# Zero-padded 128-row products and a moved carried-state product in a hybrid mLSTM / Mamba-2 step

### Which function is being tuned?

```python
y = jnp.einsum('btsgr,bsgrp->btgrp', wts, xc)                                       # decay products
y = y + jnp.einsum('btgn,bgrpn->btgrp', Cc, hs) * jnp.exp(acum)[..., None]          # carried-state product
to_end = jnp.exp(acum[:, -1:] - acum) * dtc
hs = jnp.exp(acum[:, -1])[..., None, None] * hs + jnp.einsum('bsgr,bsgrp,bsgn->bgrpn', to_end, xc, Bc)   # state update
```

### What does the change do?

The operands of the 96-row products become 128 rows high; the last 32 rows are set to zero once and the products run over all 128 rows. In the Mamba-2 layer the carried-state product of pairs 1 to 3 moves from the odd slot to the slot before, between the decay products and the fold of the pair before; pair 0's stays. GpSimd issues the load of `b_sT` ahead of the wait for the `b_s` buffer and the load of `b_s`, which stood first.

```diff
-            a_k3 = sb("a_k3", [3 * TS, P], F32R, st)
+            a_k3 = sb("a_k3", [P, P], F32R, st)
-            a_vm = sb("a_vm", [3 * TS, NB, A_DV], F32R, st)
+            a_vm = sb("a_vm", [P, NB, A_DV], F32R, st)
-            b_x3 = sb("b_x3", [3 * TS, P], F32R, st)
+            b_x3 = sb("b_x3", [P, P], F32R, st)
-            b_bm = sb("b_bm", [3 * TS, NB, P], F32R, st)
+            b_bm = sb("b_bm", [P, NB, P], F32R, st)
...
+            def b_carried(u, k):
+
+                wait(pe, b_spr, u.times(4).plus(max(k - 1, 0)))
+                wait(pe, b_sT_in, u.times(4).plus(k + 1).times(16))
+                for b in range(NB):
+                    g = b % 4
+                    m = mm(ps[TS * g:TS * (g + 1), M3, P:2 * P], b_cm_of[b], b_sT[:, b, :], b < 4, b >= 4)
+                m.then_inc(b_yraw, 1)
...
                     mm(ps[:, M1, 0:T], b_sel[:, 1, :], b_nac2[:]).then_inc(b_rowsr, 1)
-                    wait(pe, b_cmr, u.plus(1))
-                    wait(pe, b_spr, u.times(4).plus(k))
-                    wait(pe, b_sT_in, u.times(4).plus(k + 1).times(16))
-                    for b in range(NB):
-                        g = b % 4
-                        m = mm(ps[TS * g:TS * (g + 1), M3, P:2 * P], b_cm_of[b], b_sT[:, b, :], b < 4, b >= 4)
-                    m.then_inc(b_yraw, 1)
+                    if j == 1:
+                        wait(pe, b_cmr, u.plus(1))
+                        b_carried(u, 0)
...
                         mm(ps[rows, M2, TP:T], b_xdt[:, 2, hc], b_dec[:, e, TP + P:SC], False, False)
+                    if k < 3:
+                        b_carried(u, k + 1)
                     mm(ps[:, M2, TP:T], b_ys, fold[:], False, True).then_inc(b_yst, 1)
...
+            V.memset(a_k3[3 * TS:P, :].bitcast(F32), 0.0)
+            V.memset(a_vm[3 * TS:P, :, :].bitcast(F32), 0.0)
...
+            V.memset(b_x3[3 * TS:P, :].bitcast(F32), 0.0)
+            V.memset(b_bm[3 * TS:P, :, :].bitcast(F32), 0.0)
...
                 if j in (1, 3, 5, 7):
                     k = (j - 1) // 2
                     n = u.times(4).plus(k)
-                    until(b_s_out, n.times(16))
-                    pool.dma_start(b_s[:], d["b_s"][n.value]).then_inc(b_s_in, 16)
                     if not (u.base == B_GROUPS - 1 and k == 3):
                         until(b_yraw, n.plus(1))
                         load_state(n.plus(1))
+                    until(b_s_out, n.times(16))
+                    pool.dma_start(b_s[:], d["b_s"][n.value]).then_inc(b_s_in, 16)
```

More of the change, by code:

```diff
@@ L1808, in a_mix @@
                     until(a_klow, u.plus(1))
-                    G.tensor_tensor(a_vm[:], a_v3[:].bitcast(F32).unsqueeze(1).to_broadcast([3 * TS, NB, A_DV]),
+                    G.tensor_tensor(a_vm[0:3 * TS], a_v3[:].bitcast(F32).unsqueeze(1).to_broadcast([3 * TS, NB, A_DV]),
                                     in_batch[0:3 * TS, :].unsqueeze(2).to_broadcast([3 * TS, NB, A_DV]), ALU.mult).then_inc(a_vmask, 1)
@@ L1921, in b_mix @@
                     until(b_blow, u.plus(1))
-                    G.tensor_tensor(b_bm[:], b_b3[:].bitcast(F32).unsqueeze(1).to_broadcast([3 * TS, NB, P]),
+                    G.tensor_tensor(b_bm[0:3 * TS], b_b3[:].bitcast(F32).unsqueeze(1).to_broadcast([3 * TS, NB, P]),
                                     in_batch[0:3 * TS, :].unsqueeze(2).to_broadcast([3 * TS, NB, P]), ALU.mult).then_inc(b_bmask, 1)
```

### Where does the old version spend its time?

How to read it: one execution, slowest core, us unless ns; L and a number is a source line. 1 busy time by engine, 2 the same in 40 slices (tenths; PEclk the granted TensorE clock), 3 DMA queues, 4 the chain that set the end, 5 groups by cost and what they waited for, 6 DMA issues and landing times.

```text
span 3074.0 us, 63889 instructions
## 1 busy us (share of the span) xinstructions
PE 3038.3 (99%) x23166; PEld 2991.2 (97%) x23166; DVE 2171.0 (71%) x3613; ACT 1459.1 (47%) x2238; POOL 568.6 (18%) x1140
## 2 busy tenths in 40 slices
PE   7999999999999999999999999999999999999998
PEld 7999999999999999999999999999999999999998
DVE  7767667777546776568999788777777764677754
ACT  5443435444434444455555455444554443444443
POOL 2111112111001111112444323234311100011110
PEclk9999999999999999999999999999999999999999
DMA  6455554444454444555565555555444445544454
GB/s 219 159 197 177 181 179 164 164 164 163 155 169 173 164 164 156 170 190 177 207 220 212 214 203 204 194 209 208 163 161 164 164 156 168 177 164 164 153 171 143
DMA packets 92418, 545.94 MB, mean 178 GB/s; under 512 B 11801, under 2 KB 12641, under 8 KB 45169
## 3 DMA queue, kind: packets, MB, share of 16 engines
q1 hardware_dynamic: 73456, 469.34, 44.1%
q0 software_dynamic: 18816, 74.62, 6.6%
HBM read 510.92 MB, written 32.99 MB: 177 GB/s over the span
## 4 chain that ended last, share of the span: by engine, by line
PE 98%; DVE 1%; ACT 0%; DMA 0%; issue 0%; DVEq 0%; SPq 0%; ACTq 0%
PE ps L445 31%; PE ps L447 31%; PE ps L446 30%; PE ps L454 6%; PE ps L475 1%; DVE hn_lo L1201 0%; DMA x<-x_in 0%; DVE x L1735 0%; DVE rstd L1193 0%; DVE w_lo L1172 0%; ACT L797 0%; DVE w_lo L1244 0%; DVE sumsq L1655 0%; DVE a_rows L1282 0%; DVE b_io L1660 0%
## 5 line engine op out<-in xcount | busy, mean ns | idle before, releaser
L445 PE MATMUL ps<-hn_hi,w_hi 128*128 128x288 f32 x4896 | 1462.4, 299 | 16.6 <-DVE hn_lo L1201 9.9
L446 PE MATMUL ps<-hn_lo,w_hi 128*128 128x288 f32 x4896 | 1446.9, 296 | 0.0
L447 PE MATMUL ps<-hn_hi,w_lo 128*128 128x288 f32 x4896 | 1442.2, 295 | 0.0
L1172 DVE TENSOR_TENSOR w_lo<-w_raw,w_hi 128x1024 fp32r<-128x1024 f32 x960 | 1124.4, 1182 | 382.5 <-ACT w_hi L788 286.0
L445 PEld LDWEIGHTS ps<-hn_hi,w_hi 128*128 128x128 f32 x4896 | 920.0, 188 | 26.3 <-issue 21.0
L447 PEld LDWEIGHTS ps<-hn_hi,w_lo 128*128 128x128 f32 x4896 | 924.5, 189 | 0.0
L446 PEld LDWEIGHTS ps<-hn_lo,w_hi 128*128 128x128 f32 x4896 | 922.2, 188 | 1.1
L788 ACT ACTIVATE w_hi<-w_raw 128x1024 fp32r<-128x1024 f32 x480 | 508.1, 1059 | 553.9 <-PE ps L447 516.5
L793 ACT ACTIVATE w_hi<-w_raw 128x1024 fp32r<-128x1024 f32 (+1 forms) x480 | 444.5, 926 | 487.7 <-PE ps L447 474.1
L447 PE MATMUL ps<-act_hi,w_lo 128*128 128x288 f32 x1408 | 417.4, 296 | 0.0
L445 PE MATMUL ps<-act_hi,w_hi 128*128 128x288 f32 x1408 | 416.1, 296 | 0.0
(11 more groups left out here) (296 smaller groups left out, 3193.1 us busy)
## 6 DMA issues: line engine op xcount, KB each, us to landing
w_raw<-wf_up_in SPq DMA_DIRECT2D x176, 1024.0 KB, 4.8
w_raw<-wf_down_in SPq DMA_DIRECT2D x128, 704.0 KB, 4.1
w_raw<-wb_in_in SPq DMA_DIRECT2D x80, 1024.0 KB, 4.9
w_raw<-wa_in_in SPq DMA_DIRECT2D x47, 1024.0 KB, 4.9
w_raw<-wb_out_in SPq DMA_DIRECT2D x32, 1024.0 KB, 5.0
w_raw<-wa_out_in SPq DMA_DIRECT2D x16, 1024.0 KB, 4.9
b_sT<-b_sT_in POOLq DMA_DIRECT2D x32, 512.0 KB, 4.6
b_s<-b_s_in POOLq DMA_DIRECT2D x32, 512.0 KB, 3.9
```

What stands on the lines that cost most here:

```text
L445: nc.tensor.matmul(out, w_hi[:, s, col], hi[:, t, :], start=first and k == 0, stop=False)
L446: nc.tensor.matmul(out, w_hi[:, s, col], lo[:, t, :], start=False, stop=False)
L447: m = nc.tensor.matmul(out, w_lo[:, s, col], hi[:, t, :], start=False, stop=end)
L1172: TT(w_lo[:, s, cols], w_raw[:, s, cols], w_hi[:, s, cols].bitcast(F32), ALU.subtract).then_inc(w_low, 1)
```

### How long did it take before?

| | |
|---|---|
| time, median of 3 runs | 3075.93 us (3074.95 to 3076.3) |
| profiled execution: its time, its span | 3075.63 us, 3074.0 us |
| TensorE matmul busy | 3038.3 us, 99% of the span, 23166 matmuls |
| VectorE, ScalarE, GpSimd busy | 71%, 47%, 18% |
| chain of work that ended last | TensorE 98%, VectorE 1% |
| mean granted TensorE clock | 0.996 of full |
| transfers, issue to landing, median | `b_sT` 4.6 us (3.7 to 7.9), `b_s` 3.9 us, 512 KB each, 32 of each |
| TensorE waits for other engines, in all | 23.4 us, all but 7.8 us of it at the start |

### What was expected?

TensorE was taken to bound the kernel, with 98% of the chain that ended last. Move 2.4 plus rows of zeros 0.5 minus late load 0.4 gave 2.5 us less: 3073.4 us, range 3066 to 3079.

### Faster or slower?

New time over old: 1.0033, so close to no change.

The changed kernel takes 3086.21 us (median of 8 runs, 3081.47 to 3092.64) against 3076.30 us of the kernel before (8 runs, 3074.95 to 3078.51): a ratio of 1.0033 with a 95% interval of 1.0023 to 1.0042, so 10 us or 0.33% slower. Its runs spread over 11 us where those of the kernel before spread over 3.6 us.

The account below looks back on a forecast made before the run.

Parts of the forecast that it names:

- just in time: Pair 1's carried product, needed at 1528.1: load issued at 1523.62 lands 1527.5 to 1528.2; 0.1 us in half of 8 groups, 0.4 us.
- The saving of the move: Carried products behind the decay products spare a change into and out of 32-column tiles: about 0.1 us each, 24 products, 2.4 us.
- the favourable end: Faster side: tile changes vanish wholly (0.2 us x 24), state update's entry costs 0.1 us less in 40 places; 9 us go.
- The rows of zeros: 128 instead of 96 rows in 512-column products on TensorE: 0 to 1 us gained for all 96; memsets fall where TensorE does not wait.
- The slow side: Pair 1's load lands after 7.9 us in all 8 groups, 3.4 us each, 27 us: 3101 us; slower given 0.05.
- the margin of the estimate: Pair 1's carried product: landing of its load at 1527.5 to 1528.2 against the product's start at 1528.1.

### Why was the prediction wrong?

The change moved the carried-state product of pairs 1 to 3 of each group of heads one slot ahead, a slot being one weight chunk's projection of 48 matmuls. The main cause of the 10 us is that `b_sT`, the sample states that this product reads, lands too late for the place to which pair 1's product was moved: its load goes out just behind a weight chunk and lands 6.0 us later. With only that load issued earlier on GpSimd, ahead of the `b_xw` product, and every other engine's program untouched, the kernel took 3078.26 us instead of 3086.21 us, 2.7 us above the kernel before beside it where the changed kernel was 9.9 us above, and the trace has no wait for `b_sT`. With pair 1's product alone back in its old slot it took 3076.60 us, also without such a wait.

- **The load, "just in time", was the step that failed, and in it the landing time.** The prediction saw that pair 1's product would come one projection after pair 0's, put its need 8.1 us after pair 0's product starts and the issue of its load at 3.6 us, and let the load land 3.9 to 4.6 us after the issue, as the medians of the kernel before said: 0.4 us lost in all. Need and issue came out as worked out: in the group of that sum the load was issued 3.6 us after pair 0's product started, and pair 1's product, without its wait of 1.59 us, would have started after 8.1 us. The load took 6.0 us to land. The term was 0.4 us and is 9.8 us in the profiled run. A weight chunk of 1024 KB had gone out 0.2 us ahead of the load; its queue moved 0.94 MB before GpSimd's queue moved a packet. In the one group without a chunk just ahead the load took 3.8 us and nothing waited, and when it was issued 2.0 us ahead of the chunk it took 3.7 us. The trace of the kernel before had this landing: there the load of `b_s` stood in that very place, 0.2 us behind the chunk (1024 KB), and took 7.1 us.

```profile
w_raw<-wb_in_in SPq DMA_DIRECT2D x1, 1024.0 KB, 4.8
b_s<-b_s_in POOLq DMA_DIRECT2D x1, 512.0 KB, 7.1
b_sT<-b_sT_in POOLq DMA_DIRECT2D x1, 512.0 KB, 7.8
```

  The eight loads of `b_s` that go out in slot 1, behind pair 0's product, took 3.9, 7.1, 6.1, 5.9, 4.5, 7.2, 5.1 and 3.9 us; against the 4.5 us that the product leaves, they give an estimate of some 9 us of waits. The median of 3.9 us over all 32 loads of `b_s` hid it. The Trainium skill, "DMA: Bandwidth & Descriptors", section "Queues, rings and completion order", says that a DMA engine takes turns between the queues that have work for it, a whole packet at a time. The trace agrees where the early load went out 0.3 us ahead of a chunk, in one group: from 1798 to 1802 us both queues moved, 0.46 and 0.93 MB, and the two landed after 6.6 and 6.5 us. Why a load 0.2 us behind the chunk gets no turn until the chunk is nearly through, no run here shows.
- **The clock was not in the sum.** Behind three of the seven stalls of 0.4 to 2.0 us the granted clock fell to 0.50, 1.2 GHz instead of 2.4, and the slower matmuls cost another 5.1 us in the profiled run. In the kernel before, and in every run without waits for `b_sT`, the clock inside the groups stays at 1.00. Two stalls of nearly the same length, 1.5 and 1.7 us, had no such drop behind them, and the changed kernel's times spread over 11 us.
- **A second wait was missed entirely.** The decay products now wait for VectorE's decay weights (`b_dec`), which it makes from the decay rows of the slot before, in seven new places, 5.8 us. Two things meet. The carried-state product used to stand between the decay rows and the decay products; without it TensorE comes back after 6.75 us, not 7.52 us (1471.21 to 1478.73 before, 1474.23 to 1480.98 after). And GpSimd, no longer waiting for that product in the slots of the decay rows of pairs 1 to 3, starts its `b_s` product earlier, next to VectorE's splitting of weights. Before, VectorE was done before GpSimd began, and took 1.23 us:

```profile
1704.35 1.23 DVE L1172 TENSOR_TENSOR w_lo<-w_raw,w_hi 128x1024 fp32r<-128x1024 f32 x1 [0.27 <-ACT w_hi L793]
...
1705.80 1.89 POOL L1931 TENSOR_TENSOR b_s<-b_s,b_fade 128x1024 f32<-128x1024 f32 x1
```

  After, GpSimd was 0.24 us ahead, and the same operation took 2.73 us, on which the decay weights and then TensorE waited:

```profile
1713.82 1.90 POOL L1942 TENSOR_TENSOR b_s<-b_s,b_fade 128x1024 f32<-128x1024 f32 x1
...
1714.06 2.73 DVE L1179 TENSOR_TENSOR w_lo<-w_raw,w_hi 128x1024 fp32r<-128x1024 f32 x1 [0.28 <-ACT w_hi L800]
...
1720.53 0.96 PE L454 MATMUL ps<-b_dec,b_xdt 128*64 128x256 f32 x12 [0.93 <-DVE b_dec L1643]
```

  The Trainium skill, "SBUF — State Buffer", section "Who interferes with whom", says that a VectorE instruction with two SBUF inputs and a GpSimd instruction that reads SBUF block each other, the first to start going first. The rows after agree: VectorE's operation takes 1.50 us longer and ends 1.07 us after GpSimd's. In the rows before the two do not overlap, so the other order is not shown. With GpSimd's product put behind the decay weights the waits in the groups vanished. In the kernel with the early load that was worth 5.1 us (3078.26 to 3073.20 us). In the changed kernel as it is the median shows nothing of it (3086.32 us); the profiled executions, the slowest of eight and one at its median, do differ by 6.0 us, and this stays open.
- **The saving of the move was right in kind and too small.** Predicted were 0.1 us for each of 24 moved products, with 0.2 us as the favourable end; the trace shows 0.22 us, since the change from 64-column to 32-column tiles costs no more than the change from 64 columns to full tiles that it replaces. Set free of both waits, by the early load and the later `b_s` product, the changed kernel took 3073.20 us beside 3075.57 us of the kernel before, 0.1% less (interval 0.9981 to 0.9999).
- **The rows of zeros were right.** Alone they gave 3075.29 us beside 3076.22 us (ratio 0.9988 to 1.0006), and a product of 512 columns holds TensorE for 0.23 us with 96 or with 128 rows.
- **The range** (3066 to 3079 us) was drawn around the saving. The slow side was named, as a load that lands late in every group, but priced with the slowest landing of any load (7.9 us, 27 us in all) and given 1 chance in 20, while the margin of the estimate, 0.6 us at best and less than nothing at worst, made a wait in most groups the likely case.

### What carries over to other kernels?

When work moves ahead on a saturated engine, list for each of its inputs when it is issued and what else is in flight then; a landing time is taken from transfers issued beside the same neighbours, not from a median over all. Work that is taken from between a producer and its consumer was also time for the engines in between: compare the new distance with the longest chain there, and look at which operations of GpSimd and VectorE now start side by side. A margin of a few tenths of a microsecond in a stage that repeats counts as lost until a trace shows otherwise.

### What did the runs show of the hardware beyond that?

Stalls as short as 1.6 to 2.0 us in an otherwise saturated stream were followed by a granted clock of 0.50, in three of seven places of one execution, at 1.7 us of lost time each (5.1 / 3), so that a stall can cost about twice its length. A change from 64-column to 32-column tiles on TensorE cost no more than one from 64 columns to full tiles (0.89 us to the next start with either), where a separate excursion from full tiles to 32 columns and back costs 0.22 us. The landing of a load of 512 KB went with its place in time beside a weight chunk of 1024 KB: 3.7 us when issued 2.0 us ahead, 6.6 us when 0.3 us ahead (one case), 6.0 to 6.4 us when 0.2 us behind in the changed kernel.
